# Gate panels in the level steps, X copied ahead of the second receptance half, values transposed among the map products

### What does this kernel compute?

```python
h = rms_norm(x, pre_mix_g)                       # x: (1, 512, 1024), float32
proj = h @ w_in                                  # q, k, v | r, k, v, low ranks | gates
z = z + (z_prev - z) * rwkv_shift                # r ("receptance") is mixed with its predecessor
gates = sigmoid(proj[..., gate_col:].reshape(B, T, 2, 1024) + gate_bias)
y_attn = sink_window_attention(q, k, v, attn_sinks, rel_bias)   # window of 2 chunks of 64

def step(S, inp):                                # RWKV-7, 16 heads, S is 64 x 64 for each
    s_kk = einsum('bhij,bhj->bhi', S, -kk_t)
    S = S * w_t[:, :, None, :] + s_kk[..., None] * (kk_t * a_t)[:, :, None, :] \
        + v_t[..., None] * k_t[:, :, None, :]
    return S, einsum('bhij,bhj->bhi', S, r_t)

bonus = sum(r * k * r_k, -1) * v
y_rwkv = (group_norm(y) * ln_x_w + ln_x_b + bonus) * g
merged = gates[0] * (y_attn @ w_branch[0]) + gates[1] * (y_rwkv @ w_branch[1])
x = x + rms_norm(merged @ w_out, post_mix_g)
x = x + rms_norm(square(relu(rms_norm(x, pre_ffn_g) @ w_ff_up)) @ w_ff_down, post_ffn_g)
```

### What does the change do?

- Head: one transfer of columns moves to the other queue, X comes in four parts and not five, the first slab in one transfer; 18 warming matmul groups and not 14.
- Panels: three more buffers (`extra`) hold panels 4 to 6 of the own-row weights, loaded once the slabs are done.
- Diagonals: VectorE copies two of the four row groups of the second diagonal, in ScalarE's place.
- Receptance: ScalarE copies X for the transposition and the XX tiles after the first half and ahead of the second; the halves have PSUM banks of their own, and two small matmuls are added behind the gate panels.
- Gate A is evicted and its tanh taken in the level steps, not ahead of them.
- Gate panels: of the 8 of each pair, 2 now run in the level steps of 32 columns and 6 among the map products, where all 8 stood.
- Map products: key transposes go to bank 5, a unit ahead; Kt has two buffers.
- Values and bonus: the eight value transposes and their evictions stand in the map products of the second pair, the bonus arithmetic too; the product of gate A goes behind the first state step, and its turn behind the last.

```diff
+    extra = [at_kib(f"extra{i}", [D], k) for i, k in enumerate((34, 38, 54))]
-    Kt = at_kib("Kt", [8, CH], 108)
+    Kt = [at_kib(f"Kt{i}", [8, CH], k) for i, k in enumerate((108, 106))]
...
     def panel_slot(n):
+        if RING <= n < RING + len(extra):
+            return extra[n - RING], S("extra_in"), len(extra) - 1
...
+            if RING <= n < RING + len(extra):
+                sp.wait_ge(S("slab_mm"), NSLAB)
...
         for n in range(first_panel[GA_J] + 5, first_panel[GB_J]):
             panel_mm(n)
+        pe.wait_ge(S("r_raw"), 2)
+        for _ in range(2):
+            mm(bank(5), ones[:], scanm[:], start=True, stop=True)
...
-        def gate_panel(i):
-
-            panel_mm(first_panel[GB_J] + i)
+        level_panel = {7: first_panel[GB_J], 9: first_panel[GB_J] + 1, 19: first_panel[BA_J], 21: first_panel[BA_J] + 1}
+        map_panels = ((2, 3), (4, 5), (6,), (7,))
+
+        def values_to_tokens(n):
+
+            if n > 0:
+                pe.wait_ge(S(("v_odd", "v_even")[n % 2]), (n + 1) // 2)
+            for mm_ in range(4):
+                r = tr(bank(7)[:, P * mm_:P * mm_ + P], vb[:, 4 * (n % 2) + mm_, P * (n // 2):P * (n // 2) + P], ident[:])
+            r.then_inc(S("v_mm"), 1)
...
                 level(u)
+                if u in level_panel:
+                    panel_mm(level_panel[u])
+                if (k, s) == (4, 1):
+                    keys_to_tokens(4 * pair)
+                    scaled_keys_to_tokens(4 * pair)
...
                 for hh in range(2):
                     n = 4 * pair + 2 * s + hh
                     solved_keys(n)
-                    gate_panel(2 * n)
-                    maps(n)
                     if n % 4 < 3:
                         keys_to_tokens(n + 1)
-                    gate_panel(2 * n + 1)
-                    if n % 4 < 3:
                         scaled_keys_to_tokens(n + 1)
+                    ready = [first_panel[GB_J + pair] + i for i in map_panels[n % 4]]
+                    if n >= 4:
+                        values_to_tokens(2 * (n - 4))
+                    panel_mm(ready[0])
+                    maps(n)
+                    if n >= 4:
+                        values_to_tokens(2 * (n - 4) + 1)
+                    if ready[1:]:
+                        panel_mm(ready[1])
...
-        for n in range(8):
-
-            b = 2 + n % 3
...
-            for mm_ in range(4):
-                r = tr(bank(b)[:, P * mm_:P * mm_ + P], vb[:, 4 * (n % 2) + mm_, P * (n // 2):P * (n // 2) + P], ident[:])
-            r.then_inc(S("v_mm"), 1)
-
-        pe.wait_ge(S("m_gated"), 1)
-        pe.wait_ge(S("g_ev"), 1)
-        turn(ytmp[0], 5, four)
...
+        receptance(0)
+        act.wait_ge(S("sv"), 2 * (BLK - 1))
+        A(XS[:, 1], XS[:, 0].rearrange("p b r c -> p b c r"), ACT.Copy).then_inc(S("xt_ev"), 1)
         act.wait_ge(S("x_back"), 4)
...
+        receptance(1)
...
-        for hh in range(2):
-            diagonal(hh)
+        diagonal(0)
+        for g in range(2, 4):
+            rows, s0 = slice(32 * g, 32 * g + 32), 32 * (g % 2)
+            for c0, c1 in ((0, 3), (3, 4)):
+                dve.wait_ge(S("asc_ev"), 4 + c1)
+                nc.vector.tensor_copy(diag[rows, 1, c0:c1], Asc[rows, c0:c1, 8:16, s0:s0 + 32]).then_inc(S("diag_v"), 1)
+        dve.wait_ge(S("diag_v"), 4)
+        diagonal(1)
```

More of the change, by code:

```diff
@@ L61 @@
 NSLAB = 1 + 2 * KC
-X_PARTS = ((0, 1), (1, 2), (2, 4), (4, 6), (6, 8))
-WARM = 14
+WARM = 18
 Q_J, GD_J, R_J, GA_J, GB_J, BA_J, BB_J, OUT_J, UP_J, DOWN_J = 0, 1, 2, 3, 4, 5, 6, 7, 8, 12
@@ L179, in build @@
         (42, (("lv_mm", 8),)), (70, (("kt_mm", 4),)), (86, (("kt_mm", 4),)), (50, (("lv_mm", 18),)),
-        (168, (("panel_mm", -2),)), (160, (("panel_mm", 0),)),
+        (160, (("panel_mm", -1),)), (168, (("panel_mm", 0),)),
         *((k, (("kt_mm", 8), ("rb_mm", 4))) for k in (78, 94)),
@@ L184, in build @@
     tail = [at_kib(f"panel{k}", [2, D], k) for k, _ in rooms]
-    EARLY = {GB_J: ((4, 0),), BA_J: ((2, 1), (2, 2), (4, 3))}
+    EARLY = {GB_J: ((6, 0),), BA_J: ((2, 1), (2, 2))}
     beta_t = nc.dram_tensor("beta_d", [16, CH, BETA], F32, kind="Internal")
@@ L280, in panel_slot @@
     def panel_slot(n):
+        if RING <= n < RING + len(extra):
+            return extra[n - RING], S("extra_in"), len(extra) - 1
         if n < TAIL:
-            return ring[n % RING], S(f"panel_in{n % RING}"), n // RING
+            k = n if n < RING else n - len(extra)
+            return ring[k % RING], S(f"panel_in{k % RING}"), k // RING
         k = (n - TAIL) % len(tail)
@@ L305, in panel @@
             buf, arrived, _ = panel_slot(n)
-            if n < TAIL:
-                after(sp, "panel_mm", n - RING + 1)
+            if RING <= n < RING + len(extra):
+                sp.wait_ge(S("slab_mm"), NSLAB)
+            elif n < TAIL:
+                use = n if n < RING else n - len(extra)
+                if use >= RING:
+                    last = use - RING if use - RING < RING else use - RING + len(extra)
+                    sp.wait_ge(S("panel_mm"), last + 1)
             elif n < TAIL + len(tail):
@@ L320, in panel @@
                 sp.dma_start(buf[:], src[:, k:k + 2, c0:c0 + D]).then_inc(arrived, 16)
-        sp.dma_start(par[:, 0:NCOL], cols).then_inc(S("par_in"), 16)
-        for i, (k0, k1) in enumerate(X_PARTS):
-            sp.dma_start(xs[:, k0:k1, :], xT[:, k0:k1, :]).then_inc(S(f"x_in{i}"), 16)
+        for i in range(4):
+            sp.dma_start(xs[:, 2 * i:2 * i + 2, :], xT[:, 2 * i:2 * i + 2, :]).then_inc(S(f"x_in{i}"), 16)
         slab(1)
@@ L347, in _ @@
             j = job_of(n)
-            if n == first_panel[GB_J] + 4:
+            if n == first_panel[GB_J] + 5:
                 sp.wait_ge(S("gate_add"), 1)
@@ L356, in _ @@
         sp.dma_start(row_a[:], rows[:, 0, :]).then_inc(S("row_in"), 16)
-        for n in range(TAIL + 4, first_panel[NJOB]):
+        for n in range(TAIL + 3, first_panel[NJOB]):
             if n == TAIL + 6:
@@ L456, in _ @@
         for i in range(2):
+            if i == 1:
+                pool.wait_ge(S("x_back"), 4)
+                for s in range(2):
+                    ms(Q16[s][:].rearrange("p a b -> p (a b)"), 0.0).then_inc(S("xs_init"), 1)
             pool.wait_ge(S("r_raw"), 2 * i + 2)
@@ L463, in _ @@
             TT(r_i, r_i, rprev[:], ALU.add).then_inc(S("r_done"), 1)
-        pool.wait_ge(S("x_back"), 4)
-        for s in range(2):
-            ms(Q16[s][:].rearrange("p a b -> p (a b)"), 0.0).then_inc(S("xs_init"), 1)
         pool.wait_ge(S("r_done"), 2)
@@ L712, in _ @@
         pe.wait_ge(S("job_ev"), 4)
-        pe.wait_ge(S("r_raw"), 2)
-        turn(ytmp[1], 5, four, CH + 1)
+        pe.wait_ge(S("at_ev"), 8)
+        turn(ytmp[1], 4, four, CH + 1)
         for n in range(first_panel[GA_J] + 5, first_panel[GB_J]):
             panel_mm(n)
+        pe.wait_ge(S("r_raw"), 2)
+        for _ in range(2):
+            mm(bank(5), ones[:], scanm[:], start=True, stop=True)
         def attention(u):
@@ L722, in attention @@
                 pe.wait_ge(S("at_p"), 1)
+                pe.wait_ge(S("r_raw"), 4)
                 after(pe, "at_pT", i)
@@ L747, in keys_to_tokens @@
         def keys_to_tokens(n):
-            after(pe, "xb_ev", n)
+            if n % 4 == 0:
+                pe.wait_ge(S(("r_raw", "g_ev")[n // 4]), (2, 1)[n // 4])
+            after(pe, "bt_ev", n)
             for mm_ in range(4):
-                r = tr(bank(3)[:, P * mm_:P * mm_ + P], bk[:, 0, n // 2, 4 * (n % 2) + mm_, :], ident[:])
+                r = tr(bank(5)[:, P * mm_:P * mm_ + P], bk[:, 0, n // 2, 4 * (n % 2) + mm_, :], ident[:])
             r.then_inc(S("bt_mm"), 1)
         def scaled_keys_to_tokens(n):
+            if n == 0:
+                pe.wait_ge(S("yA"), 1)
             if n == 4:
@@ L766, in solved_keys @@
             pe.wait_ge(S("bt_ev"), n + 1)
+            after(pe, "xb_ev", n)
             if C == 3:
@@ L819, in _ @@
                     pe.wait_ge(S("lv_ev_2"), 4 * pair + 4)
-                    keys_to_tokens(4 * pair)
-                    scaled_keys_to_tokens(4 * pair)
                 for hh in range(2):
@@ L878, in _ @@
         pe.wait_ge(S("m_map"), 8)
+        pe.wait_ge(S("g_map"), 8)
+        pe.wait_ge(S("xb_ev"), 8)
         for g in range(2):
@@ L894, in _ @@
                 r.then_inc(S("s_mm" if c + 1 < NCH else "y_mm"), 1)
+        pe.wait_ge(S("g_ev"), 1)
+        pe.wait_ge(S("m_gated"), 1)
+        pe.wait_ge(S("bt_ev"), 8)
+        turn(ytmp[0], 5, four)
         for m in range(KC):
@@ L955, in evict @@
             A(dst, src, ACT.Copy).then_inc(S("job_ev"), 1)
-        act.dma_start(raw[0][:, 0:2, :], w_slab[0][:, 0:2, :]).then_inc(S("w_first_in"), 16)
-        act.dma_start(raw[0][:, 2:, :], w_slab[0][:, 2:, :]).then_inc(S("w_raw0"), 16)
+        act.dma_start(par[:, 0:NCOL], cols).then_inc(S("par_in"), 16)
+        act.dma_start(raw[0][:], w_slab[0]).then_inc(S("w_raw0"), 16)
         act.wait_ge(S("set"), 1)
```

(81 more changed lines are left out.)

### What did one profiled run look like?

One profiled execution on the slowest core, in us unless ns is written; L12 is line 12 of the kernel. 1 busy time (PEld: TensorE's weight loads), 2 busy tenths in 40 slices (PEclk: granted clock), 3 DMA queues, 4 the chain that ended last, 5 costly groups with the idle time before them and its releaser, 6 DMA issues.

```text
span 429.5 us, 9516 instructions; the slowest of 8 cores (417.7 to 429.5 us)
## 1 busy us (share of the span) xinstructions
PE 381.3 (89%) x4200; PEld 235.4 (55%) x4200; DVE 193.4 (45%) x313; ACT 156.5 (36%) x254; POOL 36.0 (8%) x84
## 2 busy tenths in 40 slices
PE   6899999999998867977989979997766989999995
PEld 5675776777763544414876777664664333333331
DVE  1867798637754636977722334216325120000001
ACT  2957988846732494035243202322301010111000
POOL 8101112111110010216000000000000000000000
PEclk8699999999997998999999999899988877888887
DMA  7964432208108008699066750454975999999991
GB/s 173 297 223 92 84 99 98 99 0 284 35 1 224 23 3 245 205 285 316 16 169 192 211 187 3 150 175 155 303 256 152 315 343 331 341 344 342 317 341 61
DMA packets 25785, 80.40 MB, mean 187 GB/s; under 512 B 2128, under 2 KB 6512, under 8 KB 25744
## 3 DMA queue, kind: packets, MB, share of 16 engines
q1 hardware_dynamic: 23168, 77.31, 56.2%
q10 hardware_dynamic: 2576, 2.49, 3.3%
HBM read 78.74 MB, written 1.05 MB: 186 GB/s over the span
## 4 chain that ended last, share of the span: by engine, by line
PE 75%; DMA 7%; DVE 7%; ACT 5%; issue 4%; ACTq 0%; SPq 0%; DVEq 0%
PE PS L525 27%; PE PS L482 20%; PE PS L683 7%; DMA ring<-w_in 5%; PE PS L789 3%; PE PS L774 2%; PE PS L870 2%; DMA xs<-xT 2%; PE PS L531 1%; PE PS L600 1%; PE PS L571 1%; PE PS L751 1%; PE PS L655 1%; PE PS L875 1%; PE PS L760 1%
## 5 line engine op out<-in xcount | busy, mean ns | idle before, releaser
L482 PE MATMUL PS<-r1h,whi 128*128 128x512 f32 x136 | 56.9, 418 | 5.3 <-DVE wlo L1266 2.8
L482 PE MATMUL PS<-r1h,wlo 128*128 128x512 f32 x136 | 54.3, 399 | 0.0
L482 PE MATMUL PS<-r1l,whi 128*128 128x512 f32 x136 | 54.2, 399 | 0.0
L525 PE MATMUL PS<-ring,hown 128*64 128x512 f32 (+1 forms) x128 | 38.8, 607 | 4.4 <-DMA ring<-w_in 3.6
L482 PEld LDWEIGHTS PS<-r1h,whi 128*128 128x128 f32 x136 | 26.2, 193 | 21.4 <-issue 9.3
L525 PE MATMUL PS<-panel,hf 128*64 128x512 f32 x128 | 36.0, 723 | 0.2 <-issue 0.2
L525 PE MATMUL PS<-panel,f 128*64 128x512 f32 x128 | 34.0, 700 | 0.0
L1588 DVE TENSOR_TENSOR scaled<-PS,row_b 128x512 f32<-128x512 f32 x1 | 0.7, 692 | 69.5 <-ACT sqo L1205 69.5
L482 PEld LDWEIGHTS PS<-r1h,wlo 128*128 128x128 f32 x136 | 26.3, 193 | 5.9
L482 PEld LDWEIGHTS PS<-r1l,whi 128*128 128x128 f32 x136 | 26.4, 194 | 5.3 <-issue 0.2
L525 PEld LDWEIGHTS PS<-panel,f 128*64 128x64 f32 x128 | 10.3, 157 | 22.6 <-issue 22.6
(11 more groups left out here) (251 smaller groups left out, 645.3 us busy)
## 6 DMA issues: line engine op xcount, KB each, us to landing
ring<-w_in SPq DMA_DIRECT2D x32, 512.0 KB, 5.5
panel<-w_up SPq DMA_DIRECT2D x16, 1024.0 KB, 17.0
panel<-w_down SPq DMA_DIRECT2D x16, 1024.0 KB, 22.5
raw<-w_slab SPq DMA_DIRECT2D x16, 512.0 KB, 3.9
panel<-w_br SPq DMA_DIRECT2D x4, 1024.0 KB, 7.6
ring<-w_br SPq DMA_DIRECT2D x8, 512.0 KB, 4.6
panel<-w_out SPq DMA_DIRECT2D x4, 1024.0 KB, 8.8
xs<-xT SPq DMA_DIRECT2D x3, 512.0 KB, 11.0
```

Of the source, the lines that this page charges most:

```text
L482: r = mm(bank(bank_), w[n % 3][:, kc, :], x[:, kc, :], start=(kc == 0 and k == 0), stop=(kc == KC - 1 and k == 2))
L525: r = mm(out_, lhs(k0 + i), w, start=start, stop=stop)
```

### What were the times without the change?

| | |
|---|---|
| time, median of 3 runs | 430.21 us (429.0 to 440.74) |
| profiled execution | 431.23 us |
| its span on the slowest core (core 3) | 429.5 us; cores 417.7 to 429.5 us |
| mean granted TensorE clock of core 3 | 0.921; cores 0.921 to 0.98 |
| TensorE busy | 381.3 us, 89% of the span |
| VectorE, ScalarE busy | 193.4 us (45%), 156.5 us (36%) |
| moved by DMA | 80.40 MB, mean 187 GB/s |
| chain that ended last | TensorE 75%, DMA 7%, VectorE 7%, ScalarE 5%, issue 4% |

### Faster or slower?

The kernel now needs 0.86% less time.

The changed kernel takes 0.9914 of the time of the kernel before (95% interval 0.9887 to 0.9942), which on 430.2 us is 3.7 us less; the slowest core of the profiled execution spans 425.8 us, 429.5 before. The forecast was 7.7 us less. The ratio compares undisturbed executions; over all 20 of each the medians are 430.74 us before and 439.28 us changed, because 14 of the changed kernel's 20 were longer, nearly all of them with the cores of one die or both at a lower granted clock, against 5 before that took 436 us or more, and nothing here says whether the change has a part in that.

What follows compares the result with a forecast made beforehand. The prediction took TensorE to bound the kernel nearly everywhere after the score stage, so only its idle time could be won: 430.2 - 4.8 (front) - 2.8 (middle) = 422.6 us. It predicted 422.5 us, range 417.5 to 428.5.

Steps and rivals of the forecast that it cites:

- The wait that stays there: After the last map product: a new wait of about 2.3 us on VectorE evictions, counted against the gain.
- the 0.8 us that the forecast counted there: Ahead of the state stage: idle 1.14 and 1.38 us and exposed turn 0.6 go, against 2.3 us wait; net 0.8.
- Two panels of each pair in the level steps: Level steps: gate panels fill eviction holes, 0.79 us in each pair, with smaller ones beside them about 2 us gained.
- the 0.79 us ahead of the map products: Holes before the first map transposes, 0.79 us in each pair, to go with gate panels in the level steps.
- The middle as a sum: Gate panels in level steps about 2 us, moved value transposes and turn net 0.8: about 2.8 us gained.
- Front: Ahead of the level steps: earlier panels, receptance half off the path; first level step near 195.2, gain 4.8 us.
- State stage: Small matmuls carrying the state: the forecast's sum has no term for this stage.
- Tail: Weights and TensorE at a clock near 0.81; both start earlier with the middle, so the gain passes on whole.
- The way to the slower side: Level and map stage: fewer holes lower the clock, 60 us at 0.81 cost 12.6 more; slower by over 2%: 0.04.

### Why the forecast missed

The kernel got faster by 3.7 us, not by 7.7. The direction was right. The forecast put 4.8 us in front of the level steps, where 2.7 came; 2.8 us between the first level step and the state stage (the small matmuls that carry the state through the chunks), where 3.1 came; and nothing on the state stage, which took 1.9 us back. Unless said otherwise, times are means of the 8 cores.

- **The main cause of the gain: the gap ahead of the state stage closed, and the work around it was repacked.** From the last map product to the state stage it takes 2.2 us instead of 7.9, because the value transposes (4.0 us) now stand among the map products and the turn of gate A (0.6 us) behind the stage. The wait that stays there was forecast at 2.3 us and is 2.2. The transposes are not free in their new place: the second pair's map products grew from 23.9 to 26.4 us with most of them in and one of their seven panels of gate weights out (the eighth stood behind the last map product). From the key transposes that open this pair's map products to the state stage that is 3.2 us less, of which 2.2 us are two panels that now stand in the level steps. Set against the 0.8 us that the forecast counted there, what is left is 1.0.
- **Two panels of each pair in the level steps: forecast 2 us, worth 0.3.** With all four put back among the map products, it takes 99.5 us from the first level step to the state stage; the changed kernel takes 99.2, the kernel before 102.3. The level steps do hide panels, 0.6 of 2.2 us in the first pair and all in the second. But the map products then stand on evictions where a panel stood (0.45 and 1.21 us in the changed trace), and so does the stretch ahead of the state stage: idle 1.60 us, and 0.60 with a panel in it. The failed step is that the forecast counted the holes that the panels fill, from the 0.79 us ahead of the map products, and none of those that they leave.
- **The middle as a sum was right (3.1 for 2.8 us), and partly by luck.** By that same run the rest of the change, with the panels in their old place, is worth 2.8 us and not 0.8. The forecast charged it with a wait of 2.3 us ahead of the state stage, and a panel standing there fills 1.0 us of that. The two terms are not independent, and no run here splits the 2.8 us any further.
- **Front: forecast 4.8 us, 2.7 measured.** The solve and its copies did better than forecast: the copies of X that the first level step reads are complete 5.6 us earlier. Panels from memory then end last: they are 3.3 us earlier, and the forecast had 4.2 for them (1.15 MB at the 252 GB/s that it quotes would be 4.6). Behind them stand two small matmuls that the change adds, 1.98 us in the trace, which the sum left out although the diff shows them. Without them the first level step comes at 192.9 us instead of 195.0, 4.8 us ahead of the old kernel; the steps behind it then take 0.8 us longer. Leaving out their price is the failed step, and with the state stage it makes up the whole miss (2.1 and 1.9 us).
- **State stage: put at nothing in the sum, and 1.9 us longer (20.5 to 22.4 us).** The failed step is to take this stage as unchanged by what runs beside it. The profile shows in it holes put down to "issue" (4.3 us together before, 5.3 now) and a mean granted clock of 0.87 before and 0.81 now. With all weight transfers held back until the last state product the stage took 13.9 us, with no hole over 0.5 us, and six of the eight cores at a clock of 1.00: 8.6 us of it is the price of transfers running beside it. Moving the values out of the gap ahead of the stage slid it onto those transfers, 6.1 MB of them instead of 5.0. The old kernel with its second half of output weights made late had a stage of 21.1 us and 5.5 MB. So the collision is shown to cost 8.6 us in all, and shown in part as the source of the added 1.9: 0.6 of it was reproduced. At the 1.3 us for each MB seen over eight kernels the added 1.1 MB would make 1.5 us, an estimate; the remainder is not isolated. The product of gate A, now in VectorE's list behind the first state step, is not it: from the first scaling of the state to the fifth the time is 3.47 us in both kernels, on every core.
- **Tail: "the gain is passed on whole" held for another reason than the one given, so by luck.** The forecast read the old slowest core, at a granted clock of 0.81. Six of the other seven cores, and all of the changed kernel's at 360 to 400 us, are at 1.00 and wait for the down weights instead (9.9 us on the changed kernel's slowest core). From the last state product to the last matmul with weights it takes 97.9 us before and 97.6 now: five panels' buffers come free with that product, and transfers at about 340 GB/s set the rest. The turn of gate A, now behind the state stage, brings a price there: its copy and a table load of 1.28 us stand in ScalarE's list ahead of the group norm, and the stretch from the last state product to the first branch product grew from 5.3 to 7.1 us. Taking both out of that path brought it back to 5.4 us and left 97.5 us to the end: it was worth nothing.
- **The way to the slower side did not come.** A clock falling in the level and map stage because holes are filled was priced at 12.6 us; it is 0.98 there on the slowest core of both kernels. The one case on record goes the other way: with the panels put back, and more idle time in the second pair's level steps (2.9 us for 1.4), the clock there was 0.94 and not 0.99.

The waits of TensorE in the changed kernel's core 6 from 300 us on (engine, line, waited for: us, times, longest; L887 belongs to the state stage, the others to the tail):

```profile
PE PS L533 <- DMA panel<-w_down: 9.9, 8, 2.1
PE PS L887 <- issue: 6.4, 2, 3.8
PE PS L923 <- DVE yc L1584: 4.3, 1, 4.3
```

In sum: 2.7 us in front and 3.1 in the middle, less 1.9 in the state stage, with 0.3 in the tail, is the 4.2 us by which the last matmul comes earlier as a mean of the cores; by the ratio the slowest core gains 3.7.

On the clock, two windows of the changed kernel's state stage:

```profile
300.00:305.00 5.00, 1.19 (x48) 1.10 (x46) 0.85 (x2) 0.00 (x0) 0.00 (x0) 0.79 0.96 295
305.00:310.00 5.00, 5.00 (x112) 5.00 (x112) 0.97 (x3) 0.00 (x0) 0.00 (x0) 0.53 0.99 298
```

TensorE was busy 1.19 of 5 us, and in the next 5 us, busy throughout, it had 0.53 of full speed, which is the lower level of 1.2 GHz nearly all the time. So this hole is paid twice. The Trainium skill, "TensorE: Matmul & The Clock Gate", Part 1 (the HAM clock gate), says that the throttled state is the default and activity releases it. The traces agree: the low level follows the hole, and with the transfers held back and no holes six cores stayed at 1.00. The same part of the Trainium skill speaks of a third state at 13/16 of the clock, which takes a whole die once three of its cores run dense matmuls. The old kernel's 0.81 from 360 to 400 us has that value, but stood on cores 2 and 3 alone, with cores 0 and 1 of the same die at 1.00; here the measurement decides.

### What carries over to other kernels?

A piece of work that is moved fills one hole and leaves another: price both, and price every instruction that the diff adds (here two matmuls of 2 us together). Then ask what else ran in the old gap, here a burst of weight transfers, and what that will now run beside. A stage of many small matmuls can be far dearer beside saturated transfers (22.4 against 13.9 us here), so test it once with the transfers held. And where the tail is set by transfers that wait for one event, only time ahead of that event counts: 1.8 us saved behind it were worth nothing.

### What did the runs show of the hardware that was not expected?

- Holes of 0.5 to 4.5 us, put down to "issue", in a stream of small matmuls for which the profile shows no other wait, on all 8 cores while the DMA engines were about 0.8 busy, and none above 0.5 us when they were 0.02 busy. The page of the profile counts 33 packets of 0.54 MB together on a queue of kind "instruction" over the whole execution. That TensorE waits for its instructions behind the weights would fit; no run here separates that from another contention.
- Two cores at a granted clock of 0.81 from 360 to 400 us, in the kernel before, on a die whose other two cores were at 1.00, with equal work on each.
